# Down projections of a streaming encoder: one joint product for the high and low parts of the last 240 tokens

**Profiler page.** The page is one execution under the profiler, slowest core; times in us unless marked ns, Lnnn a source line. Parts: engine busy times, 40 slices in busy tenths (PEclk is TensorE's granted clock), DMA queues, the critical chain, the costliest instruction groups (busy, mean ns, idle before and its releaser), DMA issues.

```text
span 1284.1 us, 24797 instructions
## 1 busy us (share of the span) xinstructions
PE 1229.3 (96%) x9677; PEld 1193.1 (93%) x9677; DVE 814.2 (63%) x1174; ACT 262.0 (20%) x514; POOL 700.0 (55%) x565
## 2 busy tenths in 40 slices
PE   6978999999999999999999998999999999999995
PEld 6966799999999999999999985799999999999995
DVE  6988477777777732116544688666877887872221
ACT  3015332111111110002111165422112112110002
POOL 6732257556656666665644432156665665566661
PEclk9989999999999999999999999899999999999998
DMA  6311123222223232233222310132222222323221
GB/s 211 116 58 34 36 67 99 82 92 87 82 84 95 82 99 87 94 98 110 83 84 65 102 60 23 34 109 89 93 82 86 93 82 82 95 84 96 88 79 71
DMA packets 35524, 108.91 MB, mean 85 GB/s; under 512 B 5984, under 2 KB 7792, under 8 KB 35472
## 3 DMA queue, kind: packets, MB, share of 16 engines
q1 hardware_dynamic: 29232, 102.51, 24.7%
q10 hardware_dynamic: 6240, 5.64, 1.5%
HBM read 103.00 MB, written 5.13 MB: 84 GB/s over the span
## 4 chain that ended last, share of the span: by engine, by line
PE 88%; DVE 8%; ACT 2%; issue 1%; DMA 0%; POOL 0%; ACTq 0%; POOLq 0%; SPq 0%; DVEq 0%
PE psum L423 28%; PE psum L425 27%; PE psum L424 27%; DVE even_winsum L1340 1%; PE psum L741 1%; PE psum L608 1%; DVE small L1561 1%; DVE even_rope_swapped L1322 1%; PE psum L756 1%; DVE even_diff L1343 0%; DVE gate_tmp L1490 0%; PE psum L582 0%; PE psum L556 0%; DVE diff_probs L1576 0%; DMA x<-in_x 0%
## 5 line engine op out<-in xcount | busy, mean ns | idle before, releaser
L423 PE MATMUL psum<-h_hi,w_hi 128*128 128x272 f32 x2032 | 593.5, 292 | 15.1 <-DVE h_lo L1177 10.8
L425 PE MATMUL psum<-h_hi,w_lo 128*128 128x272 f32 x2032 | 588.5, 290 | 0.0
L424 PE MATMUL psum<-h_lo,w_hi 128*128 128x272 f32 x2032 | 585.5, 288 | 0.0
L394 POOL TENSOR_TENSOR w_lo<-w_raw,w_hi 128x1024 fp32r<-128x1024 f32 x187 | 464.9, 2486 | 15.6
L423 PEld LDWEIGHTS psum<-h_hi,w_hi 128*128 128x128 f32 x2032 | 383.0, 188 | 20.3 <-issue 17.0
L424 PEld LDWEIGHTS psum<-h_lo,w_hi 128*128 128x128 f32 x2032 | 383.7, 189 | 0.2
L425 PEld LDWEIGHTS psum<-h_hi,w_lo 128*128 128x128 f32 x2032 | 382.9, 188 | 0.0
L391 POOL TENSOR_TENSOR tick<-tick 1x1 f32<-1x1 f32 x183 | 38.8, 212 | 530.0 <-PE psum L425 529.6
L423 PE MATMUL psum<-y_hi,w_hi 128*128 128x272 f32 x832 | 246.8, 297 | 3.6 <-DVE x L1193 2.8
L425 PE MATMUL psum<-y_hi,w_lo 128*128 128x272 f32 x832 | 242.9, 292 | 0.0
L424 PE MATMUL psum<-y_lo,w_hi 128*128 128x272 f32 x832 | 241.8, 291 | 0.0
(11 more groups left out here) (205 smaller groups left out, 1104.7 us busy)
## 6 DMA issues: line engine op xcount, KB each, us to landing
w_raw<-in_weights SPq DMA_DIRECT2D x187, 512.0 KB, 3.5
x<-in_x SPq DMA_DIRECT2D x8, 272.0 KB, 5.5
out_y<-x SPq DMA_DIRECT2D x8, 272.0 KB, 2.4
out_diff_v_new<-odd_dv ACTq DMA_DIRECT2D x1, 1024.0 KB, 6.2
out_diff_k_new<-odd_kT ACTq DMA_DIRECT2D x1, 1024.0 KB, 4.5
even_rope<-in_rope ACTq DMA_DIRECT2D x1, 544.0 KB, 3.5
odd_rope<-in_rope ACTq DMA_DIRECT2D x1, 544.0 KB, 4.0
consts<-in_consts ACTq DMA_DIRECT2D x1, 384.5 KB, 4.8
```

Of the source, the lines that this page charges most:

```text
L394: pool.tensor_tensor(w_lo[:, k], w_raw[:, k % RAW], w_hi[:, k].bitcast(F32), ALU.subtract).then_inc(w_ready, 1)
L423: pe.matmul(out, wh, xh[:, cols], start=first and n == 0, stop=False)
L424: pe.matmul(out, wh, xl[:, cols], start=False, stop=False)
L425: ins = pe.matmul(out, wl, xh[:, cols], start=False, stop=last and n == len(pairs) - 1)
```

**Timings so far.**

| What | Value |
|---|---|
| Time, median of 3 runs | 1284.98 us (1284.3 to 1286.83) |
| Profiled execution, its own time | 1286.24 us |
| Span of that execution | 1284.1 us |
| TensorE busy, products | 1229.3 us (96%) |
| TensorE busy, weight loads | 1193.1 us (93%) |
| VectorE / ScalarE / GpSimd busy | 814.2 / 262.0 / 700.0 us |
| Mean duration of the four exact products of the last norm sum (128x272 each) | 391 ns |
| Chain that ended last, by engine | TensorE 88%, VectorE 8%, ScalarE 2% |
| Stretch 1200 to 1250 us, inside the second down projection | TensorE busy 50.00 us, granted clock 1.00 |

**Computes.**

```python
def conv_ffn(h, conv_prev, w_up, conv_w, conv_b, w_down):
    gate, val = jnp.split(h @ w_up, 2, axis=-1)
    ext = jnp.concatenate([conv_prev.astype(h.dtype), gate], axis=1)
    conv = conv_b
    for j in range(CONV_W):
        conv = conv + ext[:, j:j + l] * conv_w[j]
    y = (jax.nn.gelu(conv) * val) @ w_down
    return y, ext[:, -(CONV_W - 1):]

# in the trunk, for both layers
y, conv_new = conv_ffn(h, conv_prev, ffn_w_up[layer], ...)
x = x + y
```

**Change tried.** For the down projections alone the tokens are cut at 304 instead of 272. High and low parts of the activations lie in one tensor, so that a single product with the high weights reads the last 240 tokens of both parts, 480 columns, and writes them side by side into one bank. The product with the low weights adds to the first 240 of these columns. VectorE then adds three pieces to x: the first sums of the last 240 tokens, the first 304 tokens, and, after a wait for the first piece, the second sums of the last 240 tokens.

```diff
+ONE, TWO = 304, 240
...
-        y_hi = sb("y_hi", [P, FC, T], F32R)
-        y_lo_at = top[0]
-        y_lo = sb("y_lo", [P, FC, T], F32R)
+        y_both = sb("y_both", [P, 2, FC, T], F32R)
+        y_lo_at = y_at + FC * T * 4
+        y_hi, y_lo = y_both[:, 0], y_both[:, 1]
...
-        x_upd = sem("x_upd")
+        x_upd, x_low = sem("x_upd"), sem("x_low")
...
+            def tiles_apart(acc, s, kt, both, first, last):
+
+                wh = w_hi[:, s % RING, kt * P:(kt + 1) * P]
+                wl = w_lo[:, s % RING, kt * P:(kt + 1) * P]
+                one = psum[:, 2 * acc, 0:ONE]
+                two = psum[:, 2 * acc + 1, 0:2 * TWO].rearrange("p (h t) -> p h t", h=2)
+                pe.matmul(one, wh, both[:, 0, 0:ONE], start=first, stop=False)
+                pe.matmul(one, wh, both[:, 1, 0:ONE], start=False, stop=False)
+                pe.matmul(two, wh, both[:, :, ONE:T], start=first, stop=False)
+                pe.matmul(one, wl, both[:, 0, 0:ONE], start=False, stop=last)
+                return pe.matmul(two[:, 0], wl, both[:, 0, ONE:T], start=False, stop=last)
...
-                            ins = tiles(half, d0 + k, [(f - lo, y_hi[:, f], y_lo[:, f])], f == 0, f == FC - 1)
+                            ins = tiles_apart(half, d0 + k, f - lo, y_both[:, :, f], f == 0, f == FC - 1)
...
-                    ve.tensor_tensor(halves(x[:, 4 * i + j]), halves(x[:, 4 * i + j]), pair(j % 2),
+                    xm, acc = x[:, 4 * i + j], 2 * (j % 2)
+                    ve.tensor_tensor(xm[:, ONE:T], xm[:, ONE:T], psum[:, acc + 1, 0:TWO], ALU.add).then_inc(x_low, 1)
+                    ve.tensor_tensor(xm[:, 0:ONE], xm[:, 0:ONE], psum[:, acc, 0:ONE], ALU.add)
+                    ve.wait_ge(x_low, 4 * i + (KC * layer + j + 1))
+                    settle(ve)
+                    ve.tensor_tensor(xm[:, ONE:T], xm[:, ONE:T], psum[:, acc + 1, TWO:2 * TWO],
                                      ALU.add).then_inc(x_upd, 1)
```

**Effect.** Run time stayed within half a per cent, down by 0.38%.

The changed kernel takes 1280.40 us (median of 6, 1279.63 to 1281.88) against 1285.51 us for the kernel before (6 runs, 1284.3 to 1286.83): ratio 0.9962, 95% interval [0.9952, 0.9972], 5.1 us less. The profiled execution has a span of 1277.5 us (its own time 1279.63 us).

The account below looks back on a forecast made before the run. TensorE's product stream was taken to bound the down projections, with VectorE mattering only after each layer's last chunk. 1285.0 - 4.3 (fewer products) + 0.8 (longer last additions) = 1281.5 us, range 1270 to 1287.

Parts of the forecast that it names:

- Its two terms: Down projections: 4.3 us saved by 352 fewer products, 0.8 us lost to longer last additions of the two layers.
- What bounds the stage: Down projections: only TensorE's product stream counts, without idle time; VectorE's additions hide behind the next chunk except each layer's last.
- A fixed price of each product, 352 x 12 ns: Down projections: some 12 ns per product are not columns; 352 products and weight loads fewer save 4.3 us.
- The rival reading: Down projections: 0.126 us is a weight-load floor, longer products cost their columns; 14 us less, 1272 us; no separate chance given.
- The exact products of the norm's sum: Norm's sum: 272 columns each, 0.230 us apart, twice the columns plus only 3 ns; taken as pointing to the floor.
- The additions, 0.4 us twice: End of each layer: the last addition, 0.72 us, becomes three shorter ones, 0.4 us more, twice, 0.8 us.
- the prediction's step: End of each layer: additions after the last chunk matter, so 0.4 us more was counted for both layers.
- The slow outcome: Down projections: 240-column product at exact-type rate or 480-column one stalling, 0.1 us over 352 tiles, about 1320 us; slower 0.19.

**Why the prediction was right, and where its terms were off.**

The main cause of the measured gain is the shorter stream of products in the two down projections: 133.2 us became 131.42 us in each, 3.6 us of the 5.1 us measured (1285.51 to 1280.40 us, ratio 0.9962, interval [0.9952, 0.9972]). The forecast was 1281.5 us from that mechanism, a gain of 3.5 us. Its two terms were both too large and cancelled: the traces show 3.6 - 0.35 = 3.2 us where 4.3 - 0.8 was written. Some 2 us more came from an effect that it didn't have, so that part of the measured gain is not its merit.

**What bounds the stage.** The prediction said that TensorE's stream alone counts in the projections. It held: in both kernels the products follow one another with no wait from the first to the last, and the three additions for a chunk hide behind the next chunk.

**A fixed price of each product, 352 x 12 ns, written as 4.3 us (it is 4.2).** The sign held, and fewer products did cost less. The size was 3.6 us, and its parts were other than told. Six products of 272 columns take 0.757 us, 77 ns beyond 1,632 columns at 2.4 GHz, 12.8 ns each; the five of the change take 0.747, 13.3 ns each. With the joint product taken apart again and the rest of the change kept, the tile took 0.753 us: the missing product is worth 6.7 ns, not 12. The other 1.2 us of the 3.6 come from what is left of the change without it, the cut at 304 instead of 272 and the order of the products, which puts all those with the high weights first; which of the two it is wasn't isolated. Nor is the price the same for every product: beside its columns, one of 240 took 9 ns (0.109 us to the next start), one of 304 10 to 17 ns (0.137 to 0.144 us), the joint 480 18 ns (0.218 us), 480 in a single stretch 13 ns (0.213 us). Two products of 240 took 0.220 us together, so the joint one saves only 2 ns in its own place, and the rest of the 6.7 shows at its neighbours.

The Trainium skill, "TensorE: Matmul & The Clock Gate", section "Wait — 56ns, not 53.3ns?", states a fixed cost of about 2.5 ns beside the columns for back-to-back matmuls at 2.4 GHz. The traces here have 13 ns on average for products of this rounded type that each bring a weight load, and here the measurement decides.

**The weight load as a floor.** The rival reading, that 0.126 us is a floor, that longer products pay for their columns alone, and that the kernel would take 1272 us, fell: a 240-column product took 0.11 us to the next start, and 480 columns still took 13 to 18 ns beyond their columns. The exact products of the norm's sum, with next to nothing beside twice their columns, were no guide to the rounded ones. A floor exists, only lower. With the tokens cut at 480 + 64 instead of 304 + 240, the weight loads around the short products stood 0.11 us apart, none began before the product in front of its own did, and the product behind a short one was late: a projection took 153.6 us and the kernel 1327.6 us. With the cut at 352 + 192, five products as in the change, a projection took 136.1 us and the kernel 1291.2 us, 0.5% slower than before: the product behind the 192-column one started 0.023 us late. In the changed kernel the 240-column product and the one behind it take 0.253 us together, their columns and 13 ns each, so nothing is lost there; but 0.109 us to the next start leaves no room above a load of 0.11. The same page of the Trainium skill gives a weight load as its columns over 1.2 GHz (section "LDWEIGHTS (loading the stationary operand)"); for 128 columns that makes an estimate of 107 ns. The 0.11 us between two loads in the trace agree; the record of a single load is longer, 0.19 us.

**The additions, 0.4 us twice.** Once 0.35 us: the last three additions take 1.10 us where one took 0.72, and the end of the kernel waits for them. At the end of layer 0 the price was nothing. There the prediction's step failed: it took each layer's end to be on the path, but the next projection's first product starts 0.11 us after the last one of the down projection, since it begins with feature chunks that have long been ready.

**What was missing.** Stream and additions give 3.2 us; 5.1 us were timed, and 5.4 us when the changed kernel was run again (1279.74 against 1285.15 us). The other 2 us aren't in the code that changed. The runs point to TensorE's granted clock in stages that the edit doesn't touch. At the end of layer 1's differential attention the same 65 products took 13.63 us at a granted clock of 0.75 before the change and 10.63 us at 1.00 after it. The timed executions of the changed kernel also spent less time at half clock: by their mean granted clocks (0.9883 and 0.9888 with the change, 0.9868 and 0.9866 before) about 29.8 and 28.6 us against 34.0 and 34.5, an estimate. In the attention's end 6.8 us at half clock (half of 13.63) cost 3.0 us; at that rate the 4.2 to 5.9 us fewer are worth 1.9 to 2.6 us, which is the size of what is missing. With the change in layer 0 alone the kernel was 3.0 us faster where the stream gives 1.75, and its time at half clock was some 5 us shorter than before; with it in layer 1 alone the kernel was 0.6 us faster where stream and additions give 1.4, and its time at half clock was 4 us longer. Both differ from the stream's figure to the side that the clock says.

Why the change leads to less time at half clock is not shown. In eight profiled executions the attention's end had full clock three times, 10.6 us, each time behind a layer-0 projection in the changed form, 1.75 us shorter (the change twice, and the change in layer 0 alone); in the five others (before, layer 1 only, and the three other cuts or forms) the clock was 0.75 to 0.86 and it took 12.1 to 13.6 us. That fits a gain from reaching the attention earlier, but no kernel moved the attention without touching the projection. The kernel with layer 1 alone changed speaks against this as the whole reason: up to its second projection it runs the same instructions as the kernel before, and yet it had 4 us more at half clock.

**The slow outcome.** The prediction feared that the 240-column product would fall to the slower rate of exact float32 products, or that the product which reads two separate stretches would stall between them, 1320 us. Neither came: the 240-column product took 0.11 us to the next start, and the joint one some 5 ns more than 480 columns in one stretch.

**What to carry to other kernels.**

Where every product brings its own weight load, count the price of a tile as columns at the granted clock plus 9 to 18 ns for each product, and let no product be shorter than the load behind it: here the load takes 0.11 us, so 240 columns lose nothing and 192 cost more (23 ns) than a saved product gives (7 ns). Look for that loss at the product after the short one, since the short one itself looks cheap. And ahead of each addition moved or lengthened, ask which chunk the next stage starts with: only the end of the kernel paid.

**What the runs showed of the hardware that was not expected.**

- The price of a short product shows at the one behind it: 480 columns took 0.213 us to the next start behind 480, 0.27 behind 128 and 0.30 behind 64. Above the load's floor the product in front doesn't settle it: in the uneven cut with six products, 304 columns behind 240 took 0.138 us in one place of the tile and 0.144 us in another.
- The same 65 products at the end of the attention, with VectorE and ScalarE equally busy, took 10.63, 12.14 or 13.63 us at granted clocks of 1.00, 0.86 and 0.75. A difference of 1.5 or 3.0 us between two profiles of this kernel can be the clock of a stage that the edit doesn't touch; the granted clock of each stage is to be compared before a cause is looked for in the code. Ahead of the first down projection, where all eight kernels have the same code, the profiles differ as well: it began between 445.58 and 448.39 us.
